# PEER expert rows: u and v joined in one table of 8 KB rows, gathered once per slot into six buffers

### What does this kernel compute?

```python
def one_chunk(args):
    xch, ech, gch = args
    act = jax.nn.gelu(jnp.einsum('chkd,cd->chk', u_tab[ech], xch))
    return jnp.einsum('chk,chkd->cd', gch * act, v_tab[ech])
```

### Which lines change?

The tables u and v, (32768 x 1024) each, become one table `uv` of 32768 rows with 2048 floats, the u row first and the v row behind it. One indirect DMA per slot brings 128 rows of 8 KB. Six buffers `uvrow[:, e % 6]` take the place of four and four; a buffer is free again when PE has used its v half. Indices are read straight from `expert`, so `ix` and its copy go. DVE, ACT and the gelu work on pairs of slots (`PAIR`), with one more small product (`gx`, the input times the gate) and a shorter chain behind the tanh; diagonals have four buffers of their own. All expert steps and all gathers are written out, without loops. The zero matmuls go: the first and the last matmul of a tile open and close the accumulation. The space for DMA descriptors in SBUF falls from its default of 16384 bytes a partition to 4096. The names of the new code: `row_in(e)` is the semaphore and count that say that row e has landed.

```diff
-UR = VR = STEP
-IXB = 4
+PAIR = 2
+NB = 6
+NW = 4
+SCRATCH = 4096
...
-                if n % 2:
-                    f["expert_steps"](l, s, t, at + n, 1)
-                    n += 1
-                if n < STEPS:
-                    with eng.Fori((at + n) // 2, (at + STEPS) // 2) as i:
-                        f["expert_steps"](l, s, t, i, 2)
+                for i in range(at + n, at + STEPS):
+                    f["expert_steps"](l, s, t, i, 1)
...
-                for a in range(2):
-                    mm(acc[a][:, :], zeros[:, :], h2tok[:, t, 0:512], start=True, stop=False, skip_group_check=True)
...
+                for e in range(i * STEP, (i + 1) * STEP):
+                    vrow = uvrow[:, e % NB, D:2 * D]
+                    pe.wait_ge(*row_in(e))
+                    pe.wait_ge(diag_ready.sem, e + 1)
+                    first, last = e % NE == 0, e % NE == NE - 1
+                    mm(acc[0][:, :], diag[:, e % NW, :], vrow[:, 0:512], start=first, stop=last)
+                    mm(acc[1][:, :], diag[:, e % NW, :], vrow[:, 512:D], start=first, stop=last).then_inc(v_used.sem, 1)
...
+                for p in range(i * STEP // PAIR, (i + 1) * STEP // PAIR):
+                    act.wait_ge(poly_ready.sem, p + 1)
+                    ac(th[:, p % 2, :], poly[:, p % 2, :], ACT.Tanh, scale=GELU_S * GELU_C).then_inc(th_ready.sem, 1)
+                    act.wait_ge(w_ready.sem, p + 1)
+                    for j in range(PAIR):
+                        e = p * PAIR + j
+                        if e >= NW:
+                            act.wait_ge(v_used.sem, e - NW + 1)
+                        ac(diag[:, e % NW, :], ident[:, :], ACT.Copy, scale=wexp[:, p % 2, j:j + 1]).then_inc(diag_ready.sem, 1)
...
+                    for j in range(PAIR):
+                        e = p * PAIR + j
+                        urow = uvrow[:, e % NB, 0:D]
+                        dve.wait_ge(*row_in(e))
+                        v.tensor_tensor_reduce(urow, urow, h2tok[:, t, :], 1.0, 0.0,
                                                ALU.mult, ALU.add, x[:, j:j + 1]).then_inc(u_used.sem, 1)
+                    dve.wait_ge(u_used.sem, (p + 1) * PAIR)
                     v.tensor_tensor(pol, x, x, ALU.mult).then_inc(gelu_step.sem, 1)
+                    dve.wait_ge(gelu_step.sem, 2 * p + 1)
+                    v.scalar_tensor_tensor(pol, pol, 1.0 / GELU_C, x, ALU.add, ALU.mult).then_inc(poly_ready.sem, 1)
+                    at = p * PAIR - q * NE
+                    v.tensor_tensor(g, x, gate[:, s, t, at:at + PAIR], ALU.mult).then_inc(gelu_step.sem, 1)
+                    dve.wait_ge(gelu_step.sem, 2 * p + 2)
+                    dve.wait_ge(th_ready.sem, p + 1)
+                    if p >= 2:
+                        dve.wait_ge(diag_ready.sem, (p - 1) * PAIR)
+                    v.scalar_tensor_tensor(w, th[:, p % 2, :], 1.0, g, ALU.add, ALU.mult).then_inc(w_ready.sem, 1)
+                    dve.wait_ge(w_ready.sem, p + 1)
...
+                pool.wait_ge(*v_ready.at("expert", l, s, t))
+                for k in range(NE):
+                    e = q * NE + k
+                    if e >= NB:
+                        pool.wait_ge(v_used.sem, e - NB + 1)
+                    pool.indirect_dma_start(uvrow[:, e % NB, :], None, dram["uv"],
+                                            bass.IndirectOffsetOnAxis(ap=expert[:, s, t, k:k + 1], axis=0)).then_inc(uv_in[e % NB].sem, 16)
```

More of the change, by code:

```diff
@@ L170, in build @@
         expert = sb("expert", [P, 2, TT, NE], U32)
[L171 to L178, removed]
+        uvrow = sb("uvrow", [P, NB, 2 * D])
+        dots = sb("dots", [P, 2, PAIR])
+        poly = sb("poly", [P, 2, PAIR])
+        th = sb("th", [P, 2, PAIR])
+        gx = sb("gx", [P, 2, PAIR])
+        wexp = sb("wexp", [P, 2, PAIR])
+        diag = sb("diag", [P, NW, P])
         iota16 = sb("iota16", [P, TOPK])
@@ L661, in expert_start @@
                 pe.wait_ge(*read_s.at("h2", l, s, TT - 1, 1))
-                for a in range(2):
-                    mm(acc[a][:, :], zeros[:, :], h2tok[:, t, 0:512], start=True, stop=False, skip_group_check=True)
             def expert_steps(l, s, t, i, n):
[L667 to L671, removed]
-                        mm(acc[0][:, :], diag[:, j, :], vrow[:, j, 0:512], start=False, stop=False, skip_group_check=True)
-                        mm(acc[1][:, :], diag[:, j, :], vrow[:, j, 512:D], start=False, stop=False,
-                           skip_group_check=True).then_inc(v_used.sem, 1)
+                for e in range(i * STEP, (i + 1) * STEP):
[5 more added lines that the diff above has]
+                    mm(acc[1][:, :], diag[:, e % NW, :], vrow[:, 512:D], start=first, stop=last).then_inc(v_used.sem, 1)
             def expert_end(l, s, t):
-                for a in range(2):
-                    ins = mm(acc[a][:, :], zeros[:, :], h2tok[:, t, 0:512], start=False, stop=True, skip_group_check=True)
-                ins.then_inc(*full.mark("acc", l, s, t))
                 turn_y(l, s, t)
@@ L864, in expert_steps @@
             def expert_steps(l, s, t, i, n):
-                for g in range(n):
-                    b = g if n == 2 else i % 2
-                    act.wait_ge(poly_ready.sem, i * n + (g + 1))
-                    ac(th[:, b, :], poly[:, b, :], ACT.Tanh, scale=GELU_S).then_inc(th_ready.sem, 1)
-                    act.wait_ge(w_ready.sem, i * n + (g + 1))
-                    for j in range(STEP):
-                        act.wait_ge(v_used.sem, i * n * STEP + (STEP * (g - 1) + j + 1 + V_0))
-                        ac(diag[:, j, :], ident[:, :], ACT.Copy, scale=wexp[:, b, j:j + 1]).then_inc(diag_ready.sem, 1)
+                for p in range(i * STEP // PAIR, (i + 1) * STEP // PAIR):
[7 more added lines that the diff above has]
+                        ac(diag[:, e % NW, :], ident[:, :], ACT.Copy, scale=wexp[:, p % 2, j:j + 1]).then_inc(diag_ready.sem, 1)
             def expert_end(l, s, t):
-                act.wait_ge(*full.at("acc", l, s, t))
+                act.wait_ge(v_used.sem, (peer_tiles.index((l, s, t)) + 1) * NE)
                 for a in range(2):
@@ L911, in _ @@
             done(v.memset(ones[:, :], 1.0))
-            done(v.memset(zeros[:, :], 0.0))
             done(v.memset(upad[:, :, :], 0.0))
@@ L1236, in expert_steps @@
                 q = peer_tiles.index((l, s, t))
[L1237 to L1243 removed]
+                for p in range(i * STEP // PAIR, (i + 1) * STEP // PAIR):
+                    x, pol, w, g = dots[:, p % 2, :], poly[:, p % 2, :], wexp[:, p % 2, :], gx[:, p % 2, :]
+                    for j in range(PAIR):
[3 more added lines that the diff above has]
+                        v.tensor_tensor_reduce(urow, urow, h2tok[:, t, :], 1.0, 0.0,
```

65 lines of the change are left out of this document (6 added, 59 removed).

### What did one profiled run look like?

How to read it: one execution, slowest core, us unless ns; L and a number is a source line. 1 busy time by engine, 2 the same in 40 slices (tenths; PEclk the granted TensorE clock), 3 DMA queues, 4 the chain that set the end, 5 groups by cost and what they waited for, 6 DMA issues and landing times.

```text
span 3928.9 us, 31801 instructions
## 1 busy us (share of the span) xinstructions
PE 2789.3 (71%) x8036; PEld 1497.8 (38%) x8036; DVE 1954.1 (50%) x4964; ACT 588.1 (15%) x1510; POOL 1749.9 (45%) x1732
## 2 busy tenths in 40 slices
PE   7786745967877886478787677678756266667677
PEld 2464633623333454233353232255446022222222
DVE  0234496475456647823545444425437744444443
ACT  0122001112222110011111111112200011111111
POOL 0000005666566643245566677710000377767775
PEclk9785867988888998799898888886588688888888
DMA  8120216988878875399789899931011499989998
GB/s 294 70 97 0 87 53 224 384 303 294 291 267 304 294 280 207 130 380 374 274 320 331 299 332 350 332 128 54 1 54 54 143 333 336 339 292 337 336 337 292
DMA packets 244558, 943.55 MB, mean 240 GB/s; under 512 B 27451, under 2 KB 31198, under 8 KB 228704
## 3 DMA queue, kind: packets, MB, share of 16 engines
q0 software_dynamic: 221184, 805.40, 57.3%
q1 hardware_dynamic: 23264, 136.80, 9.5%
HBM read 941.05 MB, written 1.05 MB: 240 GB/s over the span
## 4 chain that ended last, share of the span: by engine, by line
PE 38%; DVE 18%; DMA 16%; issue 15%; POOL 10%; ACT 1%; POOLq 1%; SPq 0%; DVEq 0%; ACTq 0%
DMA vrow<-in_v_dram,ix 15%; PE acc L672 9%; PE acc L673 8%; POOL vrow L1312 5%; POOL urow L1303 4%; PE bank L490 4%; PE bank L424 3%; DVE urow L1243 2%; PE bank L526 2%; PE bank L612 2%; PE obank L545 2%; PE bank L634 2%; DVE scratch L1171 1%; PE bank L534 1%; PE bank L493 1%
## 5 line engine op out<-in xcount | busy, mean ns | idle before, releaser
L672 PE MATMUL acc<-vrow,diag 128*128 128x512 f32 x1536 | 953.5, 707 | 614.7 <-DMA vrow<-in_v_dram,ix 604.8
L1243 DVE CUSTOM_DVE_ANT_0 urow<-urow,h2tok 128x1024 f32<-128x1024 f32 x768 | 925.7, 1225 | 714.6 <-DMA urow<-in_u_dram,ix 705.0
L1303 POOL DMA_INDIRECT urow<-in_u_dram,ix x768 | 817.1, 1064 | 682.5 <-DVE dots L1243 363.8
L1312 POOL DMA_INDIRECT vrow<-in_v_dram,ix x768 | 849.3, 1106 | 334.2 <-issue 213.2
L673 PE MATMUL acc<-vrow,diag 128*128 128x512 f32 x1536 | 894.0, 667 | 0.0
L672 PEld LDWEIGHTS acc<-vrow,diag 128*128 128x128 f32 x1536 | 320.6, 222 | 1076.4 <-issue 762.9
L1296 POOL COPY ix<-expert 128x4 uint32 (+1 forms) x192 | 83.5, 435 | 1145.9 <-DVE expert L1213 1145.2
L673 PEld LDWEIGHTS acc<-vrow,diag 128*128 128x128 f32 x1536 | 336.8, 219 | 456.0 <-issue 456.0
L876 ACT ACTIVATE diag<-ident,wexp 128x128 f32<-128x128 f32 x768 | 296.3, 399 | 1014.3 <-PE acc L673 987.1
L634 PE MATMUL bank<-hT,w_sb 128*128 128x256 f32 x768 | 182.4, 399 | 45.5 <-ACT hT L745 27.0
L424 PE MATMUL bank<-w_sb,cvec 128*2 128x256 f32 x768 | 173.6, 385 | 49.8 <-DMA w_sb<-in_mod_dram 49.8
(11 more groups left out here) (196 smaller groups left out, 2086.5 us busy)
## 6 DMA issues: line engine op xcount, KB each, us to landing
w_sb<-in_mod_dram SPq DMA_DIRECT2D x48, 1024.0 KB, 6.7
w_sb<-in_in_dram SPq DMA_DIRECT2D x34, 1024.0 KB, 5.1
w_sb<-in_wq_dram SPq DMA_DIRECT2D x24, 1024.0 KB, 4.8
w_sb<-in_out_dram SPq DMA_DIRECT2D x12, 1024.0 KB, 4.8
urow<-in_u_dram,ix POOLq DMA_INDIRECT x768, 5.9
vrow<-in_v_dram,ix POOLq DMA_INDIRECT x768, 6.2
mixT<-in_keys_dram SPq DMA_DIRECT2D x3, 1024.0 KB, 4.8
scratch<-in_fdft_dram SPq DMA_DIRECT2D x2, 1280.0 KB
```

The lines of the kernel that those rows point to most:

```text
L672: mm(acc[0][:, :], diag[:, j, :], vrow[:, j, 0:512], start=False, stop=False, skip_group_check=True)
L1243: v.tensor_tensor_reduce(urow[:, j, :], urow[:, j, :], h2tok[:, t, :], 1.0, 0.0, ALU.mult, ALU.add, x[:, j:j + 1]).then_inc(u_used.sem, 1)
L1303: pool.indirect_dma_start(urow[:, j, :], None, dram["u"], bass.IndirectOffsetOnAxis(ap=ix[:, b, j:j + 1], axis=0)).then_inc(u_in[j].sem, 16)
L1312: pool.indirect_dma_start(vrow[:, j, :], None, dram["v"], bass.IndirectOffsetOnAxis(ap=ix[:, b, j:j + 1], axis=0)).then_inc(v_in[j].sem, 16)
```

### How long did it take before?

| | |
|---|---|
| median of three runs | 3935.58 us |
| profiled execution: span from first to last instruction | 3928.9 us |
| busy share: PE, DVE, ACT, POOL | 71%, 50%, 15%, 45% |
| gathers (queue q0): bytes, share of the 16 DMA engines | 805.40 MB, 57.3% |
| other loads (queue q1): bytes, share | 136.80 MB, 9.5% |
| PE on expert matmuls (L672 and L673) | 953.5 and 894.0 us |
| DVE on dots (L1243) | 925.7 us, 1225 ns each |
| ACT on diagonals (L876) | 296.3 us, 399 ns each |
| POOL on gathers (L1303, L1312) | 817.1 us at 1064 ns, 849.3 us at 1106 ns |

### What happened to the run time?

Run time went down by 5.1%.

The changed kernel takes 3733.91 us (median of 3 runs, 3731.77 to 3741.83) where the kernel before took 3935.58: a ratio of 0.9493 (95% interval 0.9467 to 0.9518). The forecast was 3839 with a range down to 3770.

The account below looks back on a forecast made before the run. POOL's queue was taken to bound the last gather stretch, and the DMA after the change. Stretches A +10, B -50 and C -56 sum to -96: 3928.9 - 96 + 6.7 = 3839 us, range 3770 to 3950.

Parts of the forecast that it names:

- POOL holds C: C, latent of layer 1 (3100 us to the end): POOL's own queue accounts for the whole 12.37 us step of four experts.
- A gather of 8 KB rows costs what one of 4 KB does, or double: POOL's step after the change: 5.7 us at the same price, 9.9 at double, either below what the DMA needs.
- What is late next: the DMA: Stretches of gathers alone: the DMA becomes the bound, 362 GB/s per full share, 357 GB/s at 0.985, 11.8 us a step.
- rival 2: Steps of gathers: 8 KB rows go better than 4 KB ones, at 382 GB/s, -74 us, 3765 in all; chance 0.09.
- Can six rows keep the DMA full?: Last gather stretch: a buffer's round takes 13.2 to 14.8 us, six rows cover 17.4, margin 2.6 to 4.2 us.
- Tile boundary: Step across two tiles, 28.5 us before, 15.5 after: -13 in latent of layer 1, -12 latent of layer 0, -10 A.
- End of a stretch: From last tanh to the sum's copy, 18.6 us become 4.8; net -8 in C and in B (latent of layer 0).
- Written-out steps: Loops go on all engines: 0 us, with bounds of -5 and +10, as no row shows a code fetch.
- A: Context of layer 0, 600 to 1616 us, gathers beside latent mixing: +10 us in sum, ends of -30 and +110.
- Rival 3: Look-ahead of six rows too short beside the mixing: all unit, Hyena and norm steps 18 to 19 us, 3979; chance 0.16.
- Rival 1: Gathers: the DMA is at its limit already, share not above 0.94, steps stay at 12.4 us, 3904; chance 0.14.
- rival 4: Gathers of 8 KB rows are split or take POOL over 2.5 us, so the change fails: 3960; chance 0.04.

Follow-up runs that it names:

- one-by-one kernel: The changed kernel with the two pairs on both sides of 16 labels, and experts taken up singly on DVE and ACT (PAIR = 1): 3596.02 us, ratio 0.9147.

### Why was the prediction wrong, point by point?

- *POOL holds C.* Right in sign: the copies alone are worth 74 us, and nearly all of POOL's waits in C of the changed kernel are for PE. Its sum filled the step, but the buffers stood right behind it, since removing 1.9 us of POOL gave 0.5.
- *A gather of 8 KB rows costs what one of 4 KB does, or double.* 1136 ns: the low end. It didn't enter the sum, but it does enter the cycle.
- *"What is late next: the DMA."* This step failed. It put the DMA as the bound of C at 357 GB/s, 11.8 us a step; measured are 387 to 393 GB/s and 10.7 to 11.0 us, set by the buffers' cycle of 16.1 us, while the DMA had room up to 423. Counted from the last tanh of each step, the steps of C gave 93 us instead of 35 and those of B's second tile 47 instead of 20: 85 of the 93 us between the two changes of the span. I divided 340 by 0.94, took 362 GB/s as the rate of a full share and so made it a property of gathers. The runs gave 350 to 419 for it. 382, the upper end, was still low; rival 2 came nearest (3765, chance 0.09). Its reason is part of the cause: at equal buffers 8 KB rows give 4 to 6%.
- *"Can six rows keep the DMA full?"* The second half of the same error. I added 5.45 us of landing, scaled from the least that a row showed, to 7.8 to 8.5 us of work. The work was about right: 7.1 us and 0.4 of return. The landing was not: under this load it takes 8.6. So no margin of 2.6 to 4.2 us was there, and the five- and four-buffer runs show it. The two errors point in opposite ways: the DMA could do more than I allowed for, the six buffers less.
- *The HBM limit of the Trainium skill* ("DMA: Bandwidth & Descriptors", Specifications), about 358 GB/s a core: gathers alone moved 423 GB/s over 270 us, so it doesn't bound this kernel. The note under the same page's table (Measured) calls it each core's part with both cores of the HBM domain streaming; here one core runs. The fixed 2 us stand in the page's section on the anatomy of one DMA; no run here separates them.
- *Tile boundary* -13 in C: from the last tanh of one tile to the last tanh of the next tile's first step, 28.5 us became 16.1 (3371.6 to 3387.7), -12. Right. *End of a stretch* -8: what is left of C after steps and boundary is -10. Right. *Written-out steps* 0, bounds -5 and +10: by themselves, with POOL's loop, they gave -9 (-3 to -15), a little more than the bound.
- *A* +10, measured +17. Differential units: forecast 19.0, measured 19.4 to 21.4 (26.5 for the one across the tile boundary); windowed units: 12.1, measured 10.9; query steps 20.8, measured 20.0. The wait in the units is seen as it was put; for the other steps only the times are compared. The remedy for the units and the other steps of their form, which the forecast didn't look for, is worth 80 us.
- *Rival 3*, look-ahead too short beside the mixing: its place was right (14.46 us of POOL without a buffer in a unit), but it decides in 8 units and a few syncs, not in all. *Rival 1* (share can't rise above 0.94) and *rival 4* fell: 0.98, and 1136 ns.

### What carries over to other kernels?

Where a ring of buffers feeds an engine, work out the cycle of one buffer with the landing time under load, and divide by the count; if that is near the pace, every microsecond in the cycle counts, on engines with time to spare too, and taking rows up one by one can beat batching. A DMA share near 1 doesn't say that no more bytes fit (0.98 at 393 GB/s here, 1.01 at 423): compare the GB/s with the highest that any stretch shows. Where a producer and a consumer meet inside a step, put the step's side work on both sides of the meeting.

### What did the runs show of the hardware that I had not expected?

- At a share of 0.98 to 1.01 the 16 engines moved 373, 393, 403 and 423 GB/s in C of kernels that gather the same rows. The highest is 423 over 270 us for gathers alone, and 427 over 100 us with weight loads beside them.
- 8 KB rows against 4 KB ones at equal buffers (four): 372 against 350 GB/s per share. With six buffers: 395 to 401 against 381 to 383.
- The median from issue to landing of a 1 MB gather was 7.5 us with four buffers, 7.7 with five and 8.6 with six in C, 9.7 in the one-by-one kernel, and 12.1 beside weight loads; the least was 5.3.
- POOL took 939 ns for a gather of 8 KB rows and 940 to 946 for one of 4 KB (medians of the changed kernel, the kernel before and the one with two gathers), and 1383 on average in C of the one-by-one kernel, where DVE was busiest.
